# Gate and up projections as seven block products (Strassen), with the weight sums formed in device memory

## The chip, the cores and the metric

One NeuronCore of a Trainium2 chip runs the whole program. The metric is device time in microseconds for one launch, lower is better. Engines: PE (TensorE) multiplies, ACT (ScalarE), DVE (VectorE) and POOL (GpSimd) work element by element, SP issues DMAs.

## The reference

One layer of a hybrid decoder on 2048 prompt tokens and 8 sample tokens, width 1024, all in float32: RMSNorm, a combined input projection (sparse attention, gated DeltaNet, Mamba-2), cross-attention, and a gated convolutional feed-forward part. The change concerns the last one:

```python
# D_MODEL = 1024, D_FF = 2816, FFN_CONV = 3
# SiLU(dwconv3_causal(x W_gate)) * (x W_up), then W_down
g, u = x @ w_gate, x @ w_up            # (tokens, 2816) each
act = silu(causal_conv(g, state, conv_w)) * u
y = act @ w_down
```

The last two columns of `g` before the convolution are an output too (the new convolution state), for the prompt and for each sample.

## The kernel before

There are NTOK = 2056 tokens (padded to 17 tiles of 128). Activations stand feature-major: `hn` is [128, 8, tokens], the 1024 features in 8 k-tiles of 128. The 2816 columns of gate and of up are FT = 22 tiles of 128.

A float32 product is made of three passes at the reduced type float32r: each operand is split into a high part (rounded) and a low part (the rest), and `split_matmul` multiplies high by high, high by low and low by high into one PSUM bank. One pass is a weight load of 128x128 and a matmul of up to 512 columns.

The stages follow one another, with a barrier of all engines between them: norm and token-major projection, feature projection (`stage_feature_projection`, L357), indexer, scan, attention, mix (output projection and cross-attention), gate and up (`stage_ffn_up`, L2910), down (`stage_ffn_down`, L3099).

**Feature projection** goes over FM = 21 weight tiles of 512 KB. SP loads tile t when the products of tile t - 2 are done; POOL splits it (L164 high part, L166 low part, in `split_weights`); PE multiplies it with all tokens in five chunks of 412 (the last 408). The first 14 tiles get a convolution on DVE (L472 to L478) and a SiLU on ACT and are stored; the last 7 are stored raw and once more as two halves, and ACT's copy of the next tile (L434) waits for the store of the halves. POOL does nothing else in this stage.

**Gate and up** goes over the 22 column tiles. For each, 1 MB of weights (gate and up side by side) is loaded when the tile before the last is done, POOL splits it (L2993, L2995), and PE makes for each of the five chunks of tokens the gate and then the up product, 8 k-tiles x 3 passes = 24 matmuls each. ACT copies both out of PSUM (L3009); when all chunks are out, DVE convolves 2048 and 8 columns (L3048 to L3053), ACT applies SiLU (L3013), DVE multiplies with up (L3058), and SP stores 1.1 MB of `act` (L2945). At the start, ACT (L3019) and DVE (L3037) split the activations, chunk by chunk. Work on an engine runs in the order of its program; semaphores tie the engines.

**Down** reuses the memory of `hn` (`DownFirst`) for its weights and for `act`, so SP loads them when the last gate and up product is done; ACT and DVE split them again, and PE starts when the first tile's parts exist. A tile of 128 tokens is 120 matmuls of 512 columns in three passes (L3172 to L3174) and 4 plain ones (L3182).

## Time and profile before

| | us |
|---|---|
| Runs (3) | 4111.66, 4114.5, 4136.44 |
| Median | 4114.5 |
| Span of the profiled execution (first to last instruction) | 4109.2 |
| PE busy in the span | 3789.1 |
| DVE, ACT, POOL busy | 1947.1, 1667.5, 622.2 |
| Mean granted TensorE clock | 0.951 |

The profiled execution has no separate device time on record; its span stands 2.5 us below the fastest of the three runs and 5.3 below their median. Of the stages, feature projection takes about 473 us of the span, gate and up about 990, down about 530. Busy time of an engine is the sum of its instructions' durations; where they overlap, as PE's do, the share says that there was no gap, not how fast the engine went. The granted clock is 1.00 for the full 2.4 GHz and 0.50 for 1.2 GHz.

### The profile page before, as it was taken

The page shows a single profiled execution, that of the slowest core. Times are in us where ns is not written, and L with a number is a line of the kernel's source. Part 1 is how long each engine was busy: PE and PEld are TensorE (multiplying, and loading weights), DVE is VectorE, ACT ScalarE, POOL GpSimd, SP SyncE. Part 2 cuts the span into 40 slices and gives each one's busy share as a digit, 9 for nine tenths or more (in the row PEclk, how much of TensorE's full clock was granted, in tenths as well). Part 3 has the DMA queues.
Part 4 walks back from the last instruction along what each step waited for, and adds up shares of the span by engine and source line. Part 5 has one row for each costly group of instructions (what it writes and reads, how often), then busy time and mean ns, then how long its engine had stood idle before and what let it go on. Part 6 is the DMA issues. An engine that isn't in the chain of part 4 may idle for free. (4 is left out here: it accounts for less than half of the span.)

```text
span 4109.2 us, 53978 instructions
## 1 busy us (share of the span) xinstructions
PE 3789.1 (92%) x20439; PEld 3231.6 (79%) x20439; DVE 1947.1 (47%) x3131; ACT 1667.5 (41%) x2860; POOL 622.2 (15%) x395
## 2 busy tenths in 40 slices
PE   8999999696888888699799997999999999799999
PEld 7889999444877877588555555999999999777777
DVE  3235541695898888698377544211211221321111
ACT  5532122596999999465322333111111111311111
POOL 0012221002344443000023000121121112000000
PEclk9999999776999999799999997999999999899999
DMA  3221224501111111510344321111111111422222
GB/s 116 93 72 64 77 92 174 122 8 43 43 34 39 46 35 35 136 45 27 130 134 121 121 73 54 40 46 42 42 63 42 42 62 43 164 80 86 85 73 66
DMA packets 200902, 299.18 MB, mean 73 GB/s; under 512 B 27868, under 2 KB 160660, under 8 KB 188284
## 3 DMA queue, kind: packets, MB, share of 16 engines
q1 hardware_dynamic: 198380, 296.69, 22.2%
q8 instruction: 109, 1.79, 0.2%
q14 instruction: 77, 0.63, 0.0%
q10 hardware_dynamic: 2336, 0.07, 0.0%
HBM read 193.96 MB, written 103.47 MB: 72 GB/s over the span
## 5 line engine op out<-in xcount | busy, mean ns | idle before, releaser
L1830 ACT ACTIVATE sn_junk<-sc_score,sl_nfb 128x768 bf16<-128x768 f32 (+11 forms) x384 | 551.1, 1438 | 1.2 <-DVE sl_nfb L1810 0.9
L3048 DVE TENSOR_SCALAR fu_acc<-fu_raw,fu_extra 128x2048 f32<-128x2048 f32 x22 | 28.3, 1286 | 746.2 <-ACT fu_up L3009 746.2
L156 PE MATMUL fu_p_g<-fu_hn_hi,fu_w_hi 128*128 128x412 f32 (+1 forms) x880 | 307.4, 349 | 11.4 <-DVE fu_w_lo L3041 11.4
L156 PE MATMUL fu_p_g<-fu_hn_hi,fu_w_lo 128*128 128x412 f32 (+1 forms) x880 | 309.6, 352 | 0.0
L156 PE MATMUL fu_p_u<-fu_hn_hi,fu_w_lo 128*128 128x412 f32 (+1 forms) x880 | 308.7, 351 | 0.0
L156 PE MATMUL fu_p_g<-all_hn_lo,fu_w_hi 128*128 128x412 f32 (+1 forms) x880 | 308.2, 350 | 0.0
L156 PE MATMUL fu_p_u<-all_hn_lo,fu_w_hi 128*128 128x412 f32 (+1 forms) x880 | 306.9, 349 | 0.0
L156 PE MATMUL fu_p_u<-fu_hn_hi,fu_w_hi 128*128 128x412 f32 (+1 forms) x880 | 306.2, 348 | 0.0
L156 PE MATMUL fp_p_o<-fp_hn_hi,h_w_hi 128*128 128x412 f32 (+1 forms) x840 | 294.6, 351 | 8.8 <-DVE h_hn_lo L464 8.8
L3172 PE MATMUL fd_p_o<-fd_w_hi,fd_a_hi 128*128 128x512 f32 x680 | 271.9, 400 | 26.2 <-DVE all_hn_lo L3245 26.2
L156 PE MATMUL fp_p_o<-fp_hn_hi,h_w_lo 128*128 128x412 f32 (+1 forms) x840 | 293.8, 350 | 0.0
L156 PE MATMUL fp_p_o<-h_hn_lo,h_w_hi 128*128 128x412 f32 (+1 forms) x840 | 293.3, 349 | 0.0
L2711 PE MATMUL mc_p_mix<-wt_w_out,mc_mix 128*128 128x512 f32 x544 | 256.3, 612 | 24.4 <-DMA wt_w_out<-in_w_out 10.1
L3174 PE MATMUL fd_p_o<-fd_w_hi,all_hn_lo 128*128 128x512 f32 x680 | 265.2, 390 | 0.0
L2711 PEld LDWEIGHTS mc_p_mix<-wt_w_out,mc_mix 128*128 128x128 f32 x544 | 100.0, 194 | 136.1 <-issue 129.2
L3009 ACT ACTIVATE fu_up<-fu_p_u 128x412 f32<-128x412 f32 (+1 forms) x110 | 56.5, 514 | 352.0 <-PE fu_p_u L156 352.0
L434 ACT ACTIVATE fp_raw<-fp_p_o 128x412 f32<-128x412 f32 (+1 forms) x105 | 53.8, 512 | 353.0 <-PE fp_p_o L156 288.8
L3009 ACT ACTIVATE fu_raw<-fu_p_g 128x412 f32<-128x412 f32 (+1 forms) x110 | 56.7, 515 | 332.6 <-PE fu_p_g L156 280.3
L2993 POOL TENSOR_TENSOR fu_w_hi<-fu_w,fu_one 128x2048 fp32r<-128x2048 f32 x21 | 75.6, 3601 | 762.6 <-DMA fu_w<-in_w_gu 738.9
L156 PEld LDWEIGHTS fu_p_g<-fu_hn_hi,fu_w_hi 128*128 128x128 f32 x880 | 166.1, 189 | 12.1 <-DVE fu_w_lo L3041 11.8
L3172 PEld LDWEIGHTS fd_p_o<-fd_w_hi,fd_a_hi 128*128 128x128 f32 x680 | 128.1, 188 | 56.3 <-issue 30.3
L156 PEld LDWEIGHTS fu_p_g<-all_hn_lo,fu_w_hi 128*128 128x128 f32 x880 | 166.1, 189 | 1.9
(496 smaller groups left out, 8739.3 us busy)
## 6 DMA issues: line engine op xcount, KB each, us to landing
scratch_act<-fu_acc SPq DMA_DIRECT2D x22, 1088.0 KB, 4.9
fu_w<-in_w_gu SPq DMA_DIRECT2D x22, 1024.0 KB, 6.8
all_hn<-scratch_act SPq DMA_DIRECT2D x34, 640.0 KB, 4.6
scratch_conv<-fp_acc SPq DMA_DIRECT2D x14, 1028.0 KB, 3.9
scratch_halves<-fp_acc_lo SPq DMA_DIRECT2D x14, 1024.0 KB, 7.4
h_w<-in_w_fm SPq DMA_DIRECT2D x21, 512.0 KB, 3.6
scratch_tm<-h_out SPq DMA_DIRECT2D x17, 524.0 KB, 2.9
np_x<-in_x SPq DMA_DIRECT2D x17, 512.0 KB, 3.8
```

The lines of the kernel that those rows point to most:

```text
L156: last = pe.matmul(out, a, b, start=k == 0, stop=k == n - 1)
L434: act.activation(raw[:, i.u, 3 + at:3 + at + n], ps[:, c, 0:n], ACT.Copy).then_inc(c_raw, 1)
L1830: act.activation(self.junk[0:p, j % 2, 0:w], src, ACT.Sign, bias=self.nfb[0:p, n:n + 1].bitcast(F32), accum_out=self.cnt[0:p, n:n + 1]).th ...
L2711: last = pe.matmul(p_mix[:, c], mix[:, t % 2, k], wo[:, k, bass.ts(c, CHUNK)], start=k == 0, stop=k == KT - 1)
L2993: pool.tensor_tensor(hi, a, one[:].broadcast_to([P, 2 * G]), ALU.mult).then_inc(c_split, 1)
L3009: act.activation(dst, bank[:, 0:n], ACT.Copy).then_inc(c_cp, 1)
L3048: dve.tensor_scalar(a, raw[:, 2:2 + SEQ], taps(i.t, 2), None, ALU.mult)
L3172: pe.matmul(ps[:, t % 2, c], a_hi[:, j % RING, i], w_hi[u][:, i, n], start=f == 0, stop=False)
L3174: last = pe.matmul(ps[:, t % 2, c], a_lo[:, j % RING, i], w_hi[u][:, i, n], start=False, stop=False)
```

## The change

The product of the 1024-wide activations with gate and up is seen as a 2x2 block product: the weights are four quarters (A11, A12 gate, A21, A22 up, each 512 features x 2816 columns: first or second half of the features), the tokens are cut in pairs of blocks. Seven products of sums of blocks replace eight products (Strassen's scheme in Winograd's form). The tokens are taken in three spans of 2 x 344, 2 x 344 and 2 x 340; a unit is one span and one column tile, so there are 3 x 22 = 66 units, each with seven products of 4 k-tiles x 3 passes = 12 matmuls, in seven PSUM banks.

- **Weights.** Three quarters are used as they are, four sums (S1 to S4) are formed once, in a new array `w_sum` in device memory, by POOL's DMA queue during feature projection: two copies ahead of tile 2's split, two accumulating DMAs ahead of tile 6's, a copy, an accumulation, a copy and an accumulation ahead of tiles 9, 12, 15 and 18. Ahead of each step POOL waits for all earlier ones. Seven pieces of 256 KB are loaded for each unit.
- **Moving operands.** For each span the two halves of the features at two halves of the tokens give four differences on DVE, seven high parts on ACT and seven low parts on DVE (three) and POOL (four).
- **Outputs.** The first product is copied out by ACT; DVE makes seven sums and differences (`join`) of PSUM banks and memory, which give gate and up of both halves. Convolution, SiLU and the product with up run per unit; the two columns that a span hands to the next stand in `tail`, which is stored once at the end.
- **Weight splits.** ACT makes all high parts, POOL the low part of the first three weights, DVE those of the other four.
- **Down's first loads** (`begin`) are issued in the third unit of the last span instead of after the last product, with the rest weights and the first residual tile among them.

```diff
-                turns(pool, 2, FM, lambda i: split_weights(pool, N, i))
+                steps = sorted(Halves.SUM_STEPS) + [FM]
+                for lo, hi in zip(steps, steps[1:]):
+                    Halves.sum_step(pool, A, N["c_sum"], lo)
+                    turns(pool, lo, hi, lambda i: split_weights(pool, N, i))
...
+class Halves:
+    SPANS = [(0, 344), (688, 344), (1376, 340)]
+    A11, A12, A21, A22 = range(4)
+    S2, S1, S3, S4 = range(4)
+    ORDER = 7
+    GROUPS = [(0, 3), (3, 2), (5, 2)]
+    SOURCE = [("w_quarter", A11), ("w_quarter", A12), ("w_sum", S2), ("w_sum", S1), ("w_sum", S3),
+              ("w_quarter", A22), ("w_sum", S4)]
+    SUM_STEPS = {2: [(S1, "w_quarter", A21, False), (S3, "w_quarter", A21, False)],
+                 6: [(S1, "w_quarter", A22, True), (S3, "w_quarter", A11, True)],
+                 9: [(S2, "w_sum", S1, False)],
+                 12: [(S2, "w_quarter", A11, True)],
+                 15: [(S4, "w_sum", S2, False)],
+                 18: [(S4, "w_quarter", A12, True)]}
+    @staticmethod
+    def tokens(p, half):
+        at, n = Halves.SPANS[p]
+        return slice(at + half * n, at + half * n + n)
+    @staticmethod
+    def sum_step(pool, A, c_sum, t):
+        if t not in Halves.SUM_STEPS:
+            return
+        before = sum(len(v) for k, v in Halves.SUM_STEPS.items() if k < t)
+        wait(pool, c_sum, 16 * before)
+        rows = lambda ap: ap.rearrange("f p n -> (f p n)").rearrange("(r c) -> r c", c=2048)
+        for to, of, n, add in Halves.SUM_STEPS[t]:
+            dst, src = rows(A["w_sum"][to]), rows(A[of][n])
+            if add:
+                pool.dma_start(dst, src, accum_op=ALU.add, max_dma_last_dim=8192).then_inc(c_sum, 16)
+            else:
+                pool.dma_start(dst, src).then_inc(c_sum, 16)
...
+        H, HK, O = Halves.SPANS[0][1], KT // 2, Halves.ORDER
+        G = HK * P
+        LAST = len(Halves.SPANS) - 1
+        UNITS = len(Halves.SPANS) * FT
+        val, v_lo = s.sb_twin("v", [P, O, HK, H])
+        v_hi = s.sb("v_hi", [P, O, HK, H], F32R)
+        w0, w1, w2 = s.sb("w0", [P, 2, 3, G]), s.sb("w1", [P, 2, G]), s.sb("w2", [P, 2, G])
+        w_hi, w_lo = s.sb("w_hi", [P, O, G], F32R), s.sb("w_lo", [P, O, G], F32R)
...
+                def load_0(i):
+                    if i < UNITS:
+                        wait(sp, c_lo[0], i - 1)
+                        load(i, 0, c_w0[i % 2])
...
+                    sp.dma_start(A["act"][f, :, at:at + wide], acc[:, 0:wide]).then_inc(c_store, 16)
+                sp.wait_ge(c_sum, 16 * sum(len(v) for v in Halves.SUM_STEPS.values()))
+                load_0(0)
+                load_1(0)
+                load_2(0)
+                load_0(1)
                 sp.dma_start(extra[:], A["ffn_extra"]).then_inc(c_extra, 16)
-                turns(sp, 1, 4, body)
-                turns(sp, 4, FT, body)
-                sp.wait_ge(c_mm, 2 * NCH * FT)
-                sp.wait_ge(c_store, 16 * (FT - 2))
-                F.load_w(sp, A, 0)
-                F.load_a(sp, A, 0)
-                F.load_w(sp, A, 1)
-                F.load_w(sp, A, 2)
-                F.load_w(sp, A, 3)
-                store(Turn(FT // 2 - 1, 1))
-                sp.wait_ge(c_store, 16 * FT)
-                sp.wait_ge(c_tail, 16 * FT)
+                for i in range(UNITS):
+                    load_1(i + 1)
+                    load_0(i + 2)
+                    if i == UNITS - FT + 2:
+                        sp.wait_ge(c_vdve, 3 * len(Halves.SPANS))
+                        sp.wait_ge(c_vpool, 4 * len(Halves.SPANS))
+                        F.begin(sp, A)
+                    if i:
+                        store(i - 1)
+                    load_2(i + 1)
...
+                def product(i, o):
+                    n = span(i)[1]
+                    split_matmul(pe, ps[o][:, 0:n], [(w_hi[:, o, bass.ts(k, P)], w_lo[:, o, bass.ts(k, P)], v_hi[:, o, k, 0:n],
+                                                      v_lo[:, o, k, 0:n]) for k in range(HK)]).then_inc(c_prod, 1)
+                for i in range(UNITS):
+                    p, f, u = unit(i)
+                    before = 7 * (i - 1)
+                    pe.wait_ge(c_lo[0], i + 1)
+                    if opens(i):
+                        pe.wait_ge(c_vdve, 3 * p + 1)
+                    wait(pe, c_ea, i)
+                    product(i, 0)
+                    if opens(i):
+                        pe.wait_ge(c_vdve, 3 * p + 2)
+                    wait(pe, c_ed, before + 2)
+                    product(i, 1)
+                    if opens(i):
+                        pe.wait_ge(c_vpool, 4 * p + 2)
+                    product(i, 2)
+                    pe.wait_ge(c_lo[1], i + 1)
+                    wait(pe, c_ed, before + 5)
+                    product(i, 3)
+                    if opens(i):
+                        pe.wait_ge(c_vpool, 4 * p + 3)
+                    product(i, 4)
+                    pe.wait_ge(c_lo[2], i + 1)
+                    if opens(i):
+                        pe.wait_ge(c_vpool, 4 * p + 4)
+                    wait(pe, c_ed, before + 6)
+                    product(i, 5)
+                    if opens(i):
+                        pe.wait_ge(c_vdve, 3 * p + 3)
+                    wait(pe, c_ed, before + 7)
+                    product(i, 6)
...
+                def low(i):
+                    pool.wait_ge(c_hi[0], i + 1)
+                    pool.tensor_tensor(low_of(0), factors(i, 0), high_of(0).bitcast(F32), ALU.subtract).then_inc(c_lo[0], 1)
...
+                    low(i)
+                    if opens(i):
+                        p = i // FT
+                        pool.wait_ge(c_tsum, 4 * p + 2)
+                        moving_low(p, 3)
+                        pool.wait_ge(c_tsum, 4 * p + 3)
+                        moving_low(p, 2)
+                        moving_low(p, 4)
+                        moving_low(p, 5)
...
+                def high_0(i):
+                    if i < UNITS:
+                        act.wait_ge(c_w0[i % 2], 48 * (i // 2 + 1))
+                        wait(act, c_prod, O * (i - 1) + 3)
+                        act.activation(high_of(0), factors(i, 0), ACT.Copy).then_inc(c_hi[0], 1)
...
+                act.wait_ge(c_zero, 1)
+                for i in range(-1, UNITS):
+                    p = (i + 1) // FT
+                    if i >= 0:
+                        high_2(i)
+                        carry_in(i)
+                        first(i)
+                        if opens(i):
+                            moving_high(i // FT, 6)
+                    if closes(i):
+                        moving_high(p, 0)
+                        moving_high(p, 1)
+                    if i >= 1:
+                        carry_out(i - 1)
+                        silu(i - 1)
+                    high_0(i + 1)
+                    high_1(i + 1)
+                    if closes(i):
+                        moving_high(p, 3)
+                        moving_high(p, 2)
+                        moving_high(p, 5)
+                        moving_high(p, 4)
...
+                def join(i, o, a, b, dst, op):
+                    dve.wait_ge(c_prod, O * i + o + 1)
+                    dve.tensor_tensor(dst, a, b, op).then_inc(c_ed, 1)
+                def outputs(i):
+                    u, n = i % 2, span(i)[1]
+                    return raw[:, u, 2:2 + n], raw[:, u, 2 + n:2 + 2 * n], up[:, 0:n], up[:, n:2 * n], u3[:, 0:n]
+                def joins_6_2(i):
+                    g1, g2 = outputs(i)[0:2]
+                    q = [ps[o][:, 0:span(i)[1]] for o in range(O)]
+                    dve.wait_ge(c_ea, i + 1)
+                    join(i, 2, q[2], g1, g2, ALU.subtract)
+                    join(i, 1, q[1], g1, g1, ALU.add)
+                def joins_7_5(i):
+                    g1, g2, u1, u2, t = outputs(i)
+                    q = [ps[o][:, 0:span(i)[1]] for o in range(O)]
+                    dve.wait_ge(c_ed, 7 * i + 1)
+                    join(i, 4, g2, q[4], t, ALU.subtract)
+                    dve.wait_ge(c_ed, 7 * i + 3)
+                    join(i, 3, q[3], t, u2, ALU.add)
+                    join(i, 3, q[3], g2, g2, ALU.add)
+                def join_4(i):
+                    u1, t = outputs(i)[2], outputs(i)[4]
+                    join(i, 5, ps[5][:, 0:span(i)[1]], t, u1, ALU.add)
+                def join_3(i):
+                    g2 = outputs(i)[1]
+                    dve.wait_ge(c_ed, 7 * i + 5)
+                    join(i, 6, ps[6][:, 0:span(i)[1]], g2, g2, ALU.subtract)
...
+                def conv(i):
+                    p, f, u = unit(i)
+                    link = Link(dve, c_dve, 2 * i)
+                    n = 2 * span(i)[1]
+                    end = p == LAST
+                    m = n - NB if end else n
+                    dve.wait_ge(c_ed, 7 * i + 7)
+                    wait(dve, c_store, 16 * i)
+                    if end and opens(i):
...
                 dve.wait_ge(c_extra, 16)
-                turns(dve, 0, 2, both)
-                turns(dve, 2, FT, both)
+                for i in range(-1, UNITS):
+                    p = (i + 1) // FT
+                    if i >= 0:
+                        joins_6_2(i)
+                        low(i, 2)
+                    if i >= 1:
+                        mul(i - 1)
+                    if i >= 0 and opens(i):
+                        moving_low(i // FT, 6, 1, 1)
+                    if closes(i):
+                        moving_low(p, 0, 0, 0)
+                        moving_low(p, 1, 1, 0)
+                    if i >= 0:
+                        joins_7_5(i)
+                    if closes(i):
+                        moving_sum(p, 3, quarter(p, 0, 1), quarter(p, 0, 0))
+                    if i >= 0:
+                        join_4(i)
+                    if i + 1 < UNITS:
+                        low(i + 1, 1)
+                    if closes(i):
+                        n = Halves.SPANS[p][1]
+                        dve.wait_ge(c_tsum, 4 * p + 1)
+                        moving_sum(p, 2, quarter(p, 1, 1), val[:, 3, :, 0:n])
+                        dve.wait_ge(c_tsum, 4 * p + 2)
+                        moving_sum(p, 5, quarter(p, 1, 0), val[:, 2, :, 0:n])
+                    if i >= 0:
+                        join_3(i)
+                    if closes(i):
+                        moving_sum(p, 4, quarter(p, 1, 1), quarter(p, 0, 1))
+                    if i >= 0:
+                        conv(i)
+                mul(UNITS - 1)
...
+    def begin(self, sp, A):
+        for g in range(4):
+            self.load_w(sp, A, g)
+        for j in range(2):
+            self.load_a(sp, A, j)
+        sp.dma_start(self.w_rest, A["w_down"][:, self.S:FT]).then_inc(self.c_rest, 16)
+        sp.dma_start(self.x, A["x2"][0]).then_inc(self.c_x, 16)
...
+            "w_sum": (4, FT, P, KT // 2 * P)}
...
-    wg = _np.zeros((FT, P, 2 * D), f)
+    wg = _np.zeros((2, 2, FT, P, D // 2), f)
+        wg[i] = L[n].reshape(2, KT // 2, P, FT, P).transpose(0, 3, 2, 1, 4).reshape(2, FT, P, D // 2)
```

## Rows read from the trace of the kernel before

**Rows 1.** The page, part 1: busy us, share of the span, instructions.

```profile
PE 3789.1 (92%) x20439; PEld 3231.6 (79%) x20439; DVE 1947.1 (47%) x3131; ACT 1667.5 (41%) x2860; POOL 622.2 (15%) x395
```

**Rows 2.** Table by stretches: us, then busy us and instructions per engine, clock, DMA.

```profile
258.00:731.00 473.00, 472.22 (x2517) 470.41 (x2518) 211.59 (x151) 106.40 (x155) 91.46 (x38) 1.00 0.25 93
...
2571.00:3540.00 969.00, 969.00 (x5183) 964.50 (x5183) 187.37 (x149) 150.60 (x238) 172.82 (x42) 1.00 0.13 46
```

**Rows 3.** Timeline, PE and ACT: start us, duration us, instruction, idle before and releaser.

```profile
2551.92 2.95 ACT L3019 ACTIVATE fu_hn_hi<-all_hn 128x3296 fp32r<-128x3296 f32 x1 [5.19 <-PEq L137]
...
2560.98 0.71 PE L156 MATMUL fu_p_g<-fu_hn_hi,fu_w_hi 128*128 128x412 f32 x1 [11.44 <-DVE fu_w_lo L3041]
...
2562.86 0.55 PE L156 MATMUL fu_p_g<-fu_hn_hi,fu_w_lo 128*128 128x412 f32 x1
...
3577.26 0.77 PE L3172 MATMUL fd_p_o<-fd_w_hi,fd_a_hi 128*128 128x512 f32 x1 [26.19 <-DVE all_hn_lo L3245]
...
3584.83 0.39 PE L3172 MATMUL fd_p_o<-fd_w_hi,fd_a_hi 128*128 128x512 f32 x1
...
3586.87 0.39 PE L3172 MATMUL fd_p_o<-fd_w_hi,fd_a_hi 128*128 128x512 f32 x1
```

**Rows 4.** Groups by shape: count, busy us, mean ns, idle before and what ended it.

```profile
L3058 DVE TENSOR_TENSOR fu_acc<-fu_acc,fu_up 128x2056 f32<-128x2056 f32 x22 | 50.6, 2300 | 43.8 <-ACT fu_acc L3013 43.8
...
L3052 DVE SCALAR_TENSOR_TENSOR fu_acc<-fu_raw,fu_extra,fu_acc 128x2048 f32<-128x2048 f32 x44 | 103.5, 2351 | 5.9 <-DVE fu_acc L3049 0.2
...
L3048 DVE TENSOR_SCALAR fu_acc<-fu_raw,fu_extra 128x2048 f32<-128x2048 f32 x22 | 28.3, 1286 | 746.2 <-ACT fu_up L3009 746.2
...
L3037 DVE TENSOR_TENSOR all_hn_lo<-all_hn,fu_hn_hi 128x3296 fp32r<-128x3296 f32 x4 | 14.2, 3589 | 3.3 <-ACT fu_hn_hi L3019 3.3
...
L2995 POOL TENSOR_TENSOR fu_w_lo<-fu_w,fu_w_hi 128x2048 fp32r<-128x2048 f32 x21 | 97.2, 4629 | 1.6
...
L1001 DVE TENSOR_TENSOR sn_X<-sn_p_la,cs_masks 128x512 f32<-128x512 f32 x96 | 65.8, 685 | 34.1 <-PE sn_p_la L1328 28.0 <-PE sn_p_lb L1348 5.9
...
L247 ACT ACTIVATE np_hi<-np_hT 128x1024 fp32r<-128x1024 f32 x17 | 17.8, 1046 | 7.7 <-DVE np_hT L294 7.7
...
L166 POOL TENSOR_TENSOR h_w_lo<-h_w,h_w_hi 128x1024 fp32r<-128x1024 f32 x21 | 50.2, 2391 | 1.6
```

**Rows 5.** Timeline, DVE and POOL, in feature projection (tile 9's split).

```profile
444.72 1.86 DVE L478 SCALAR_TENSOR_TENSOR fp_acc<-fp_extra,fp_acc 128x8 f32<-128x8 f32 x1
...
446.72 4.45 DVE L477 SCALAR_TENSOR_TENSOR fp_acc<-fp_raw,fp_extra,fp_acc 128x2048 f32<-128x2048 f32 x1
...
443.88 2.67 POOL L164 TENSOR_TENSOR h_w_hi<-h_w,h_one 128x1024 fp32r<-128x1024 f32 x1 [17.19 <-DMA h_w<-in_w_fm]
...
446.63 2.39 POOL L166 TENSOR_TENSOR h_w_lo<-h_w,h_w_hi 128x1024 fp32r<-128x1024 f32 x1
```

**Rows 6.** Timeline, DVE, SP's queue and ACT, between gate and up and down.

```profile
3560.54 2.30 DVE L3058 TENSOR_TENSOR fu_acc<-fu_acc,fu_up 128x2056 f32<-128x2056 f32 x1 [1.98 <-ACT fu_acc L3013]
...
3562.87 0.35 SPq L2945 DMA_DIRECT2D scratch_act<-fu_acc  x1
...
3571.89 1.28 ACT L3188 ACT_TABLE_LOAD   x1 [11.38 <-PEq L137]
```

**Rows 7.** Table by stretches, and DMA issues: count, KB each, us to landing.

```profile
3572.00:3586.00 14.00, 8.74 (x33) 7.16 (x34) 11.53 (x11) 13.99 (x15) 0.00 (x0) 0.71 0.94 372
...
fu_w<-in_w_gu SPq DMA_DIRECT2D x22, 1024.0 KB, 6.8
...
out_kept_ffn<-in_old_ffn SPq DMA_DIRECT2D x1, 88.0 KB, 2.3
```

**Rows 8.** Timeline, POOL and ACT, in feature projection (tiles 5, 11 and 16).

```profile
356.90 2.39 POOL L166 TENSOR_TENSOR h_w_lo<-h_w,h_w_hi 128x1024 fp32r<-128x1024 f32 x1
...
491.50 2.39 POOL L166 TENSOR_TENSOR h_w_lo<-h_w,h_w_hi 128x1024 fp32r<-128x1024 f32 x1
...
631.50 0.52 ACT L434 ACTIVATE fp_raw<-fp_p_o 128x412 f32<-128x412 f32 x1 [10.73 <-DMA scratch_halves<-fp_acc_lo]
```

249 lines of the change are left out of this document (132 added, 117 removed).

## The prediction

> **What bounds the kernel now.** The busy shares come first [rows 1]: TensorE is busy 92% of the span. The table by stretches [rows 2] shows the two stages of the change. In feature projection PE is busy for 472.2 of 473 us, in the gate and up stage for all of 969 us, at a granted clock of 1.00, with 5183 matmuls in 969 us: 187.0 ns from start to start. The 349 ns shown for one matmul overlap, so pitches are counted here. DVE, ACT and POOL are at 15 to 20% there and DMA at 0.13. So PE's matmul count times its pitch is the stage, and the question is whether the new work beside it stays beside it. The stage runs from the first matmul at 2561.0 to 3551.1, since the next one starts at 3577.26 after 26.19 idle [rows 3]: 990.1 us.
>
> **PE's work.** Removed: 22 tiles x 5 chunks x 2 x 24 = 5280 matmuls of 411 columns on average. Added: 66 units x 7 products x 12 = 5544, 3696 of 344 columns and 1848 of 340. For the pitch I have two points: 187.0 at 411.2 columns and (3586.87 - 3584.83)/9 = 226.7 at 512 [rows 2, 3], so 0.394 ns a column. That gives 160.5 at 344 and 158.9 at 340. The bounds are 159 (a slope of 1/2.4 ns) and 187, if something other than columns set the pitch; I take 160.5, since the two rows lie on a line with the clock's slope. 3696 x 0.1605 + 1848 x 0.1589 = 886.8 us; 990.1 - 886.8 = **103 us less**. A unit is then 13.48 us, a product 1.93. The saving is 10%, not the eighth that seven products for eight give, because a matmul has some 16 ns that don't shrink with its columns.
>
> The Trainium skill (TensorE: Matmul & The Clock Gate, Back-to-back issue gap) gives N/2.4 + 2.5 ns for an isolated matmul. The trace disagrees: 173.8 would stand where 187.0 is measured. By the page 344 columns would take 145.8 and the stage some 80 us less; the measured pitches decide.
>
> **A unit beside PE.** Durations [rows 4], in us. DVE on SBUF pairs runs 2056 elements in 2.30 and 3296 in 3.59: 1024 in 1.23, 1376 in 1.59, 688 in 0.88. A join of 344 reads PSUM; from 512 in 0.685 I take 0.5. The convolution is about 0.48 + 2 x 0.86 + 0.3 of links = 2.5. DVE then has 7 x 0.5 + 2 x 1.23 + 2.5 + 0.88 = 9.3 of 13.48. ACT, at 1024 in 1.05 and 3296 in 2.95: two high parts of 1024, one of 1536 (1.4), one copy, one SiLU, two tiny copies, 5.3. POOL subtracts 1024 in 2.39 and 2048 in 4.63: 1536 in 3.5.
>
> But DVE and POOL exclude each other [rows 5]: an 8-element DVE instruction that started at 444.72 beside a POOL one took 1.86, until POOL's ended at 446.55; the next, 2.35 alone, took 4.45. The PSUM joins are not held: of the 96 of L1001 the mean stays 0.685 although POOL works in that stage. So DVE needs up to 9.3 + 3.5 = 12.8, still under 13.48 (in the last span the 8-column pieces add 0.4: 13.2 to 13.3). I walked a unit: DVE starts its joins when product 2 ends (5.8), has the low part that product 5 needs at 8.2 against 9.6, loses 3.5 to POOL, and ends the convolution 5.3 into the next unit, 0.5 before it is needed. **0 us**, bounds 0 and 46 (0.7 a unit).
>
> DMA: 1.84 MB of weights and 0.35 of act a unit, 162 GB/s, against 372 GB/s at a share of 0.94, so 396 at full use [rows 7]. The last pair of weights is issued behind the act store on SP, behind the product with up, at about 13; two loads of 256 KB at that rate and some 2 us land 3.5 into the next unit. ACT's high part can then be 2 us late before DVE needs it. Hidden, and what would come late next is product 5.
>
> **Start of the stage.** ACT could begin at 2551.92 [rows 3]; 9.1 us to the first matmul before. Now DVE waits for the taps, which SP issues as eleventh DMA: 2.6 MB at 396 GB/s is 6.6, plus issue and latency about 2562. Then DVE forms two low parts, three differences and a fourth, and POOL its weight part and four low parts of 1376 (3.16 each), excluding each other. Products 0 and 1 run from 2563.7 at the half clock (0.38 a matmul, 1.88 for five in rows 3), product 2 waits for POOL's second moving low part at about 2579, product 5 for the fourth at 2585. Unit 0 ends at 2591 where 2561.0 + 13.5 = 2574.5 is counted: **+17**, bounds +8 and +22.
>
> **Two changes of span.** Unit 21 (and 43) carries four differences and three low parts on DVE (7 x 1.59 = 11.1), seven high parts on ACT (1.25 each), four low parts on POOL (12.6). DVE's queue is in order, so the differences stand behind joins that wait for products 4 and 5. Product 2 of the next unit needs two of POOL's parts, which come at 28 to 30 from the start of the closing unit instead of 17.3; product 5 waits for the fourth and for the weight low part behind it. The next unit ends 15 to 19 late: **+34** for both, bounds 16 (POOL and DVE not excluding each other) and 50. What lies behind these waits on DVE, the convolution, is late too, but PE doesn't need it for a unit.
>
> **Down's loads.** In unit 46 SP issues 8.1 MB at once, 20.5 us at 396 GB/s, ahead of the act store of 45 and the last pair of weights of 47. DVE's convolution of 46 waits for that store, then product 5 of 47 for DVE: **+6**, bounds 2 and 12.
>
> **End of the stage.** Before, 3551.1 to the end of the product with up at 3562.84, then the store and the next stage's first ACT work at 3571.89 [rows 6]: the store went in behind 5.9 MB of loads. Now the tail work is on 680 columns, 6 us instead of 11.8, and the loads are long done, but the tails go out as 2816 pieces of 40 B behind the store. **-10**, bounds -14 and -3. The 5.3 us from there to the first matmul stay.
>
> **The sums in feature projection.** Eight DMAs of 22 x 128 x 512 x 4 = 5.77 MB from POOL's queue, four copying, four accumulating. A tile is 472.2/21 = 22.5 us. POOL issues steps 6's two accumulations after its split of tile 5 at 359.3, and waits for them before its split of tile 9, which PE needs at 258.8 + 9 x 22.5 = 461.3, so POOL at 456.3: 97 us [rows 5, 8]. The single accumulation of step 12 has from 493.9 to 591 as well. With x us for one, PE stalls 2x - 97 at tile 9 and x - 97 at tile 15; the last one delays nobody. x isn't in the trace. Low bound: 5.77 MB at 396 GB/s, 14.6. High bound, the only transfer within device memory: 88 KB in 2.3 us [rows 7], 39 GB/s, 147 us. I take twice the low one, 29 us, since size and not latency rules 5.77 MB and an accumulation reads twice: no stall. ACT's wait for the halves store leaves about 10 us a tile [rows 8]; shared DMA engines eat part of it: **+5**, bounds 0 and 20. POOL's own time to issue is covered by 17 us of idle before each split [rows 5].
>
> The Trainium skill (Collectives: The Full Stack, The bandwidth ceiling: the fold count and why AG ≠ RS ≠ AR) says that a reducing transfer puts two read descriptors where a copy has one, and runs at half its rate. No run here shows it; by it x would be 29.
>
> **Sum.** -103 + 17 + 34 + 6 - 10 + 5 = **-51**. The profiled execution's span is 4109.2, its median run 4114.5, so 5.3 lie around it: 4109.2 - 51 + 5.3 = 4063.5, **4064 us**.
>
> **Rivals.**
> *Accumulations too slow (slower).* POOL stands in front of PE at tile 9. Up to x = 49 nothing; at x = 74 the stall is 51 and the gain is gone; beyond 95 it is over 1% slower. At x = 120: 143 + 23, 4230 us. For it: the 39 GB/s row. Against: that row is all latency. 0.13. Between 49 and 95 it ends within 1%, at x = 69 at 4105: 0.12.
> *Span changes and start nearly hidden.* If the queues interleave better than my walk, 16 + 8 instead of 51: 4037. For it: I guessed who wins each turn. 0.15.
> *DVE with POOL becomes the unit's bound.* 0.5 us of slack; 0.7 more a unit is 46: 4110. For it: 12.8 leaves out semaphore latencies. 0.08.
> *Pitch by the isolated gap.* Matmuls at 146 ns, 80 less: 3984. Both measured widths speak against it: 0.02. It is the rule of the page named above.
>
> **Numbers.** The forecast has 0.50, and 4040 to 4090 as its own range. About 1% (41 us, below 4073 or above 4156) is what a measurement here can tell from no change. Of the forecast 0.32 lies below 4073; with 0.15 and 0.02, faster is 0.49. Same is 0.18 + 0.12 + 0.08 = 0.38, slower 0.13. The range runs from 4025, under the hidden case, to 4135, over the moderate accumulations.
>
> **What would show it.** Matmul pitch of 160 in steady units, with PE at 1.00 and no gap at product 5; gaps of 8 to 13 before product 2 of units 22 and 44 with POOL as releaser; the first product near 2563.7; the PE idle at tile 9 of feature projection zero, and the accumulations' landing times; the gap to the down stage near 16. Wrong would be a pitch above 165, a wait in every unit, or feature projection longer than 480 us.

## The result and the profile after

The changed kernel takes 4095.97 us (median of 13 executions, 4072.64 to 4103.72) against 4116.01 for the kernel before (13 executions, 4107.86 to 4140.58). The ratio is 0.9939, with a 95% interval of 0.9917 to 0.9961: 20 us less where I forecast 51, a gain that is there but under 1%. The profiled execution took 4100.84 us, span 4098.6, against 4109.2.

The table by stretches of the changed kernel, one line a stage from its first matmul to its last (two lines, 14.40 and 20.00 us, are gaps between stages): window, us, then busy us and instructions of PE, PEld, DVE, ACT and POOL, granted clock, DMA share, GB/s.

```profile
258.70:740.00 481.30, 475.95 (x2520) 473.18 (x2520) 187.74 (x150) 105.16 (x155) 92.08 (x44) 0.99 0.61 184
...
973.00:1704.70 731.70, 616.76 (x4448) 550.85 (x4448) 605.39 (x1329) 640.57 (x1002) 287.02 (x271) 0.91 0.13 38
...
2585.20:2599.60 14.40, 0.07 (x2) 0.07 (x1) 3.07 (x4) 5.02 (x4) 3.42 (x1) 0.50 0.56 199
2599.60:3546.30 946.70, 887.57 (x5544) 884.17 (x5544) 812.42 (x937) 341.22 (x456) 298.59 (x77) 0.97 0.48 160
3546.30:3566.30 20.00, 0.04 (x1) 0.07 (x1) 7.07 (x12) 6.26 (x8) 0.00 (x0) 0.58 0.38 109
```

The same stretch of the kernel before, for the scan alone:

```profile
964.90:1670.80 705.90, 600.44 (x4448) 537.09 (x4448) 603.48 (x1329) 640.91 (x1002) 287.50 (x271) 0.93 0.14 39
```

Read from first matmul to first matmul of the next stage, after less before is: feature projection +8.6, indexer -0.4, **scan +26.0**, attention +3.5, mix with the gap behind it +1.0, gate and up with the gap behind it -49.6, down +0.4. These add to -10.5, the difference of the spans. In the stage that was changed, the terms of the forecast (-103 + 17 + 34 + 6 - 10) give -56; its start was counted there, and 2.9 us of it stand in the gap behind mix, so -46.7 is to be set beside it. Attention's +3.5 need not be part of the change: that stage takes 305.7 us before and in e14, and 310.0, 309.1 and 309.8 in e12, e13 and e15, which have nothing of the change in them. What makes it 4 us longer in some executions is not shown. The large miss is the scan: the same instructions (4448 matmuls, and DVE, ACT and POOL busy within 2 us of before) take 26 us longer, with a granted clock of 0.91 for 0.93.

### The profile page after: what moved, and what is told of

It is laid out like the page before. It is cut to its first block and busy times, and to the rows that moved or that the text cites. A ratio compares the mean times of both kernels' runs of the same rounds, so it can differ in the third digit from the quotient of the medians.

```text
span 4098.6 us, 55854 instructions
## 1 busy us (share of the span) xinstructions
PE 3707.4 (90%) x20703; PEld 3151.2 (77%) x20703; DVE 2532.9 (62%) x3916; ACT 1843.7 (45%) x3073; POOL 752.7 (18%) x438
## 5 line engine op out<-in xcount | busy, mean ns | idle before, releaser
L156 PE MATMUL fu_p_m<-fu_v_hi,fu_w_hi 128*128 128x344 f32 (+1 forms) x1848 | 596.1, 323 | 73.4 <-POOL fu_v_lo L3101 33.1
L156 PE MATMUL fu_p_m<-fu_v_hi,fu_w_lo 128*128 128x344 f32 (+1 forms) x1848 | 596.5, 323 | 0.0
L156 PE MATMUL fu_p_m<-fu_v_lo,fu_w_hi 128*128 128x344 f32 (+1 forms) x1848 | 595.7, 322 | 0.0
L3096 POOL TENSOR_TENSOR fu_w_lo<-fu_w,fu_w_hi 128x1536 fp32r<-128x1536 f32 x66 | 255.1, 3865 | 897.2 <-ACT fu_w_hi L3121 897.2
L156 PEld LDWEIGHTS fu_p_m<-fu_v_hi,fu_w_hi 128*128 128x128 f32 x1848 | 352.4, 191 | 76.9 <-POOL fu_v_lo L3101 33.9
L156 PEld LDWEIGHTS fu_p_m<-fu_v_lo,fu_w_hi 128*128 128x128 f32 x1848 | 352.5, 191 | 0.0
L156 PEld LDWEIGHTS fu_p_m<-fu_v_hi,fu_w_lo 128*128 128x128 f32 x1848 | 352.3, 191 | 0.0
L3271 DVE TENSOR_TENSOR fu_acc<-fu_acc,fu_up 128x688 f32<-128x688 f32 (+1 forms) x66 | 222.7, 3374 | 0.9 <-ACT fu_acc L3166 0.9
L3203 DVE TENSOR_TENSOR fu_raw<-fu_p_m,fu_raw 128x344 f32<-128x344 f32 (+1 forms) x264 | 128.7, 508 | 89.7 <-PE fu_p_m L156 87.5
L156 PEld LDWEIGHTS fp_p_o<-fp_hn_hi,h_w_hi 128*128 128x128 f32 x840 | 159.0, 189 | 14.7 <-issue 8.9
## 6 DMA issues: line engine op xcount, KB each, us to landing
scratch_w_sum<-scratch_w_sum POOLq DMA_DIRECT2D x2, 5632.0 KB, 21.1
```

The source lines that it names most:

```text
L156: last = pe.matmul(out, a, b, start=k == 0, stop=k == n - 1)
L3096: pool.tensor_tensor(low_of(0), factors(i, 0), high_of(0).bitcast(F32), ALU.subtract).then_inc(c_lo[0], 1)
L3203: dve.tensor_tensor(dst, a, b, op).then_inc(c_ed, 1)
L3271: dve.tensor_tensor(acc[:, 0:m], acc[:, 0:m], up[:, 0:m], ALU.mult).then_inc(c_mul, 1)
```

## The scan has two rhythms

Stretches of the changed kernel's scan, one block of 44.4 us and then the parts of the next, same columns:

```profile
1078.30:1122.70 44.40, 38.15 (x279) 34.27 (x279) 38.29 (x84) 40.23 (x64) 18.09 (x18) 0.92 0.14 40
1122.70:1129.50 6.80, 6.80 (x34) 6.46 (x35) 3.38 (x8) 5.32 (x12) 3.63 (x3) 0.50 0.00 0
1129.50:1167.00 37.50, 31.27 (x246) 27.71 (x246) 34.59 (x76) 34.80 (x52) 14.33 (x15) 1.00 0.17 47
1167.00:1173.80 6.80, 6.78 (x33) 6.46 (x34) 3.49 (x8) 5.44 (x12) 3.74 (x3) 0.50 0.00 0
```

A block is the scan's work on one tile of 128 tokens. The clock is at 1.2 GHz for 6.8 us and at 2.4 GHz for the other 37.5, again and again: 15 such stretches, 44.4 us apart, and each of the blocks between them takes 44.4 us. Before, the clock records show one stretch of 6.8 and one of 3.4 us in every two or three blocks, and blocks take 41.2 to 42.9 us. What PE did just before it fell, in its timeline (start us, duration us, instruction, idle before and releaser):

```profile
1163.08 1.06 PE L1351 MATMUL sn_p_lb<-sn_TT,sn_X 128*128 128x128 f32 x8
1165.23 0.63 PE L1321 MATMUL sn_p_c<-cs_masks,sn_Am 128*128 128x128 f32 x4 [1.09 <-DVE sn_Am L1044]
1165.69 0.38 PE L1395 MATMUL sn_p_m<-cs_masks,sn_osb 128*128 128x128 f32 x2
1167.02 1.19 PE L1351 MATMUL sn_p_lb<-sn_TT,sn_X 128*128 128x128 f32 x4 [0.95 <-DVE sn_TT L1012]
```

Two pauses on DVE, 1.09 and 0.95 us, with 0.85 us of matmuls between them; the clock falls at 1167.0, at the end of the second. The same two pauses stand ahead of 14 of the 15 falls (ahead of the first they are 2.2 and 1.2 us). The half clock makes the block longer, and in this rhythm each block's pauses stand where the last one's stood against the fall before.

The pair of pauses alone does not bring a fall. In the kernel before, the same two pauses stand in most blocks with the clock at 1.00, and it falls at another pair, 11 us earlier in the block:

```profile
1228.68 0.37 PE L1310 MATMUL sn_p_c<-sn_qk 64*128 64x128 f32 x1 [1.18 <-DVE sn_kv L1022]
...
1231.35 1.73 PE L1342 MATMUL sn_p_la<-sn_X,sn_TT 128*128 128x128 f32 x8 [1.40 <-DVE sn_X L1001]
...
1231.80:1238.60 6.80, 6.80 (x34) 6.80 (x33) 6.46 (x17) 6.80 (x10) 2.38 (x4) 0.50 0.08 22
```

The changed kernel has that pair too (1.18 and 1.40 us, ahead of 1155.9 and 1158.5, say), in the stretch 1129.5 to 1167.0 at 1.00. So each block has at least two places where the clock can fall, and which of them it uses, if any, differs between the two rhythms; what decides it is not shown.

The rhythm also shows in the times. The 98 executions of the kernel before that were timed in this study fall into two groups with nothing between: 63 from 4103.9 to 4120.9 (median 4113.0) and 35 from 4134.6 to 4146.4 (4138.1). The changed kernel's 19 (13, and 6 of e1) do the same: 6 from 4072.6 to 4081.0 (4076.9) and 13 from 4095.1 to 4105.2 (4100.8). The slow group stands 24 to 25 us above the fast one. Group against group the change is worth -36 and -37 us, and the median hides 16 of them because 13 of 19 fall into the slow group instead of 35 of 98.

My first theory (A) was that the rhythm depends on how the scan's pauses meet the clock grant, and the change only shifts the odds; the rival (B) that the change slows the scan itself, by its transfers or its place in memory. The expectations below count the scan up to an earlier point (701.9 and 727.6); the stretch shown here gives 705.9 and 731.7.

## Experiments

**e1, the changed kernel again**, no edit.

> The changed kernel once more, unaltered. In its first profile the scan stage, whose code is identical, took 727.6 us against 701.9 before, and each of its blocks showed a stretch of 6.8 us at granted clock 0.5, 44.4 us apart, where before a block took 42.3 us on average. Theory A (the scan has two rhythms and how it meets the chip's clock grant decides which; the change only makes the slow one more frequent): the times fall into two groups some 23 us apart, around 4077 and 4100 us, with mean clock 0.939 to 0.940 in the fast ones and 0.936 to 0.937 in the slow ones. Theory B (the change itself slows the scan, by its transfers or where its data lie): every execution pays the 25 us, no execution comes under about 4090 us. Of each theory: the ratio to the kernel before lies within 0.992 to 0.996.

Measured: 4096.64 us median of 6; four at 4095.2 to 4105.2, two at 4074.9 and 4079.4. Its profiled execution (4095.2) has the 44.4 us blocks. Ratio 0.9908 (0.9874 to 0.9943), a little below the interval expected. Theory B's "every execution pays" falls.

**e2, the sums alone**, added to the kernel before:

```diff
+                steps = sorted(Halves.SUM_STEPS) + [FM]
+                for lo, hi in zip(steps, steps[1:]):
+                    Halves.sum_step(pool, A, N["c_sum"], lo)
+                    turns(pool, lo, hi, lambda i: split_weights(pool, N, i))
...
+                sp.wait_ge(F.c_sum, 16 * sum(len(v) for v in Halves.SUM_STEPS.values()))
                 load(Turn(0, 0))
```

> The kernel before, with the eight transfers of the weight sums added in the feature projection, where the change puts them; the gate and up stage is the old one, reads the old weights, and starts only when the sums are complete. It prices the sums alone. Both theories: feature projection longer by 8 us (the matmul pause that ends the chain there grows from about 0 to 5 us), gate and up stage unchanged at 990 us. Theory A (clock rhythm, set by the phase in which the scan is entered): the scan takes either about 702 or about 727 us, now this and now that, so in all +8 or +33 us, and the times of one kernel show both groups. Theory B (the sums in device memory slow the scan): the scan takes 727 us in every execution, +33 us throughout, about 4148 us.

Measured: 12 executions, 10 from 4139.1 to 4150.8 and 2 at 4122.4 and 4126.9. In the profiled one (4148.6) feature projection took 481.2 us (+8.2), gate and up 990.1 (unchanged), the scan 731.4. Both forms occur, as A has it, but the slow one in 10 of 12.

**e3, no sums**: the eight transfers left out, quarter blocks read in their place (so the feed-forward output is not computed).

```diff
-                    Halves.sum_step(pool, A, N["c_sum"], lo)
...
-                sp.wait_ge(c_sum, 16 * sum(len(v) for v in Halves.SUM_STEPS.values()))
...
+    SOURCE = [("w_quarter", A11), ("w_quarter", A12), ("w_quarter", A11), ("w_quarter", A21), ("w_quarter", A22),
+              ("w_quarter", A22), ("w_quarter", A21)]
```

> The changed kernel without the eight transfers that form the weight sums; its seven products read quarter blocks in their place, with the same number of bytes, so that the sums, and with them the output of the feed-forward part, are left out. Both theories: feature projection back to 473 us (-8 us), gate and up stage 946.7 us as in the changed kernel. Theory A (clock rhythm): the scan still has both forms, and executions with the slow one stand at about 4091 us, those with the fast one at about 4067 us. Theory B (the sums' transfers slow the scan): the scan is at 702 us in every execution, all of them near 4067 us.

Measured: 4067.5 to 4070.2 in five executions, 4089.1 in one. Feature projection 472.8, gate and up 947.4, scan 708.2 in the profiled one. The sums' own price is 8 us; the slow form exists without them (1 of 6).

**e4, the kernel before with two reorderings of PE in the scan**, nothing added:

```diff
-                        ssd_rows(t)
+                        ssd_rows(t, 1)
                         level_y(t, 1)
...
-                        ssd_h(t)
                         level_x(t, 5)
+                        ssd_h(t)
...
                         flip_out(t - 1)
+                    if nxt:
+                        ssd_rows(t + 1, 0)
                     if here:
                         level_yt(t, 6)
```

> The kernel before with two reorderings on TensorE in the scan alone, and nothing added: half of the decay rows' matmuls of the next block (4 of 8 heads, about 1.07 us at full clock) move into the pause of 0.94 us ahead of the last transposed product of the level, and the state's matmuls (0.9 us) move behind the fifth level's, into the pause of 1.18 us ahead of the key products. Theory A: the granted clock falls when two pauses come close behind each other (1.09 and 0.94 us within 3.4 us in the changed kernel's profile, 1.18 and 1.40 in the one before), so with one of each pair filled it no longer falls or falls seldom: granted clock in the scan above 0.98 instead of 0.95, a block below 41 us instead of 42.3, scan under 680 us, total about 4085 us or less, and no two groups of times. Theory B: the clock in the scan is not set by these pauses; only the filled pauses themselves are won, at most 1 us a block, 16 us, and low-clock stretches remain.

Measured: 4094.47 us, all six within 4090.7 to 4095.1, ratio 0.9914 (0.9888 to 0.994). Two lines of the table by stretches, the whole scan and one block:

```profile
965.00:1652.10 687.10, 589.44 (x4448) 522.08 (x4448) 602.31 (x1329) 640.62 (x1002) 287.99 (x271) 0.95 0.14 40
1329.70:1370.50 40.80, 35.18 (x281) 31.18 (x279) 37.88 (x84) 39.99 (x64) 18.07 (x18) 1.00 0.15 43
```

Ten of the 14 steady blocks take 40.8 us at full clock, and the two groups of times are gone. Theory A's mechanism is shown for the slow rhythm: one of its two neighbouring pauses filled, the clock no longer falls there and the slow group is gone. Its numbers were too good: 687 us and a mean clock of 0.95, not under 680 and over 0.98. The clock still falls in four blocks (41.8 to 43.0 us long), three times at the other pair, which e4 leaves as it was (1.20 and 1.40 us), and the scan's start and its last 12.8 us run at the half clock as before. The pause of 0.94 us is gone and the one ahead of the key products is not, so by the trace it is the rows' reordering that worked; no run has it alone. It also shows theory B's half: a block at full clock takes 40.8 us where the fastest of before take 41.2.

**e5, the same two reorderings in the changed kernel.**

> The changed kernel with the same two reorderings of the scan that stood in e4. The scan of e4 took 687.1 us, its six times lie within 4.4 us (4090.7 to 4095.1) and its granted clock no longer falls in every block. Beside e4 this run gives the change's own price without the scan's two rhythms. Theory A (what the change is worth is the sum of the other stages: feature projection +8.2, attention +3.8, mix -1.9, start of the stage +2.9, stage -43.4, end -6.2, together -37): about 4057 us, one group of times, the scan within 3 us of e4's. Theory B (the changed kernel slows the scan by itself): the scan stays 10 us or more above e4's 687, total 4070 us or more. Were the forecast's -51 right for the rest, it would be 4043 us.

Measured: 4054.96 us, 4050.7 to 4059.6; scan 684.1 us, 3.0 below e4's; against e4 **-39.5 us**. That is the price of the change with the scan's rhythm out of it: -37 was the sum of the stages, and the forecast's -51 is 11.5 too much. The two runs stood on different chips, on which the fast group of the kernel before has medians of 4113.3 and 4111.6, so some 2 us of it are open. Theory B falls.

**e6, down's first loads spread** over units 46 to 59:

```diff
-                        F.begin(sp, A)
                     if i:
                         store(i - 1)
                     load_2(i + 1)
+                    F.begin(sp, A, i - (UNITS - FT + 2))
```

> As e5, with one thing more: the first loads of the down projection (8 transfers) are no longer issued in one go in unit 46 but one at a time, each behind the unit's own store and third weight load, over units 46 to 59. In the changed kernel unit 47 took 28.9 us against 13.06 for its neighbours, +15.9, where the forecast had +6. Theory A (the unit's own store and weight pieces queue behind the burst, 21.0 us for the pieces): unit 47 at 13 to 15 us, stage shorter by 14 to 16 us, total 14 to 16 under e5. Theory B (the bytes cost the same wherever they lie, since every unit's pieces have little slack): the cost spreads over the units, total within 4 us of e5.

Measured: 4039.97 us, -15.0 against e5. Unit 47 takes 13.06 us as its neighbours do, and no other unit got longer. What it removes stands in the changed kernel's waits from 3285 to 3310 (engine, line, releaser: us, times, longest):

```profile
ACT fu_w_hi L3132 <- DMA fu_w<-scratch_w_sum: 21.0, 1, 21.0
DVE fu_acc L3259 <- DMA scratch_act<-fu_acc: 15.1, 1, 15.1
...
PE fu_p_m L156 <- DVE fu_w_lo L3199: 12.8, 1, 12.8
```

Theory A: the loads' bytes cost nothing, their coming in one go 16 us. Where the time goes stands in SP's own rows of the changed kernel:

```profile
3275.39 11.84 SPq L3346 DMA_DIRECT2D all_hn<-scratch_act  x2
...
3291.34 0.43 SPq L3030 DMA_DIRECT2D scratch_act<-fu_acc  x1
```

The burst begins at 3273.28, and SP comes to the store of unit 45 only 18.1 us later, and to the last weight pieces of unit 47 right behind it, at 3291.8 and 3292.3. The store lands another 8.1 us on, at 3299.4, and only then do DVE's convolution and, behind it, the low part that product 5 needs begin.

**e7, the four moving low parts on DVE** and not on POOL (PE then waits for all four ahead of product 4):

```diff
                         moving_sum(p, 2, quarter(p, 1, 1), val[:, 3, :, 0:n])
+                        low_of_sum(p, 3)
...
                         moving_sum(p, 5, quarter(p, 1, 0), val[:, 2, :, 0:n])
+                        low_of_sum(p, 2)
...
                         moving_sum(p, 4, quarter(p, 1, 1), quarter(p, 0, 1))
+                        low_of_sum(p, 5)
+                        low_of_sum(p, 4)
```

> As e5, with one thing more: the low parts of the four summed moving blocks (128x1376 each) are taken on DVE and not on POOL, four at the start and four at each span change. On POOL the four took 16.0 us, and DVE's passes beside them stretched: one conv pair 7.43 us against 1.90 otherwise, one low 4.85, one sum 4.05 against 1.58. Theory A (the two engines hold each other up, so the span change costs 22 us by the time in which POOL runs): a low on DVE takes about 1.6 us, conv stays at 1.9, the pause of 12.4 us ahead of product 2 falls below 7, each span change costs 10 to 16 us and not 22, the opening unit likewise, in all 15 to 30 us less than e5. Theory B (DVE is full at the span change anyway, POOL took work off it): DVE's queue gets longer by 4 x 1.6 us and more, the pause moves to products 4 and 5, total as e5 or up to 15 us more.

Measured: 4037.44 us, -17.5 against e5. POOL's and DVE's timelines at the first span change of the changed kernel, and PE's next product:

```profile
2914.39 16.01 POOL L3101 TENSOR_TENSOR fu_v_lo<-fu_v,fu_v_hi 128x1376 fp32r<-128x1376 f32 x4 [9.78 <-DVE fu_v L3243]
...
2916.28 4.05 DVE L3243 TENSOR_TENSOR fu_v<-all_hn 128x1376 f32<-128x1376 f32 x1
2920.26 3.41 DVE L3259 TENSOR_SCALAR fu_acc<-fu_raw,fu_extra 128x688 f32<-128x688 f32 x1
2923.70 7.43 DVE L3261 SCALAR_TENSOR_TENSOR fu_acc<-fu_raw,fu_extra,fu_acc 128x688 f32<-128x688 f32 x2
...
2923.34 0.66 PE L156 MATMUL fu_p_m<-fu_v_hi,fu_w_hi 128*128 128x344 f32 x1 [12.38 <-POOL fu_v_lo L3101]
```

and of e7 at the same place:

```profile
2850.47 6.40 DVE L3226 TENSOR_TENSOR fu_v_lo<-all_hn,fu_v_hi 128x1376 fp32r<-128x1376 f32 x2
...
2869.18 3.15 DVE L3232 TENSOR_TENSOR fu_v_lo<-fu_v,fu_v_hi 128x1376 fp32r<-128x1376 f32 x2
2872.25 0.57 DVE L3254 TENSOR_SCALAR fu_acc<-fu_raw,fu_extra 128x688 f32<-128x688 f32 x1
2872.85 1.90 DVE L3256 SCALAR_TENSOR_TENSOR fu_acc<-fu_raw,fu_extra,fu_acc 128x688 f32<-128x688 f32 x2
...
2867.39 0.66 PE L156 MATMUL fu_p_m<-fu_v_hi,fu_w_hi 128*128 128x344 f32 x1 [7.84 <-DVE fu_v_lo L3232]
```

A low part takes DVE 1.58 us and POOL 4.00, and DVE is slowed meanwhile: 7.43 against 1.90 us for the same two instructions. All seven low parts on one engine are faster than shared over two. The opening unit fell from 29.4 to 22.3 us, the units after a change from 34.5 and 34.1 to 30.5 and 30.3. The pause fell to 7.8, not below 7, and the unit behind a change is still 17 us too long, above the 10 to 16 expected: DVE has no idle time from 2850 to 2884 and is now the bound, theory B's half. The stage got 15.2 us shorter, 7.1 of them in its first unit. The 6.40 us for two parts that should take 3.16 lie beside POOL's weight low part.

**e9, the sums in the attention stage** (POOL does nothing else there).

```diff
+            @block.gpsimd
+            def _(pool):
+                for t in sorted(Halves.SUM_STEPS):
+                    Halves.sum_step(pool, A, c_sum, t)
```

> As e5, with one thing more: the eight transfers of the weight sums are issued by POOL in the attention stage, where it has nothing else, and not between the weight splits of the feature projection. Theory A (in the feature projection the sums delay that stage's own stores and loads; the attention stage has slack for 46 MB): feature projection back from 481 to 473 us, attention within 2 us of e5, total 7 to 9 us under e5. Theory B (46 MB cost the same in either place, since attention's loads queue behind them): attention longer by 5 us or more, total within 3 us of e5 or above it.

Measured: 4194.36 us, +139 against e5. Both theories were far off: feature projection is back at 473.3 us, but attention takes 428.2 for 309.9 and starts 30 us late. The waits of that stage:

```profile
PE at_p_l L2009 <- DMA at_v<-scratch_tm: 60.6, 1, 60.6
...
PE at_p_l L2009 <- DMA at_q_lo<-scratch_halves: 47.2, 3, 23.6
...
PE at_p_o L2035 <- DMA at_v<-in_w_xv: 46.6, 1, 46.6
```

That stage's mean DMA share, 0.24, said nothing about the moments at which PE waits for a load.

**e10, e5, e6 and e7 together**, and the wait for the taps moved behind DVE's first passes.

> Scan reorderings, spread loads of the down projection and low parts on DVE together (e5, e6 and e7 in one), and DVE's wait for the convolution taps moved from ahead of the stage's first pass to its first convolution. Theory A (the three are separate terms that add): e5's 4055 less 15 (e6), less 17.5 (e7), less 2 to 3 for the taps, since the gap at the start of the stage was 14.3 us in the changed kernel against 11.4 before: 4019 to 4021 us, 3% under the kernel before in its slower group. Theory B (they are covers of one another: with the low parts on DVE, what DVE does in unit 47 and at the span changes collides): 4030 us or more.

Measured: 4021.3 us (4015.2 to 4022.5), ratio 0.9743 (0.9712 to 0.9775). The three terms add, as theory A has it: units 0, 22, 44 and 47 take 18.4, 29.5, 30.0 and 13.1 us, the stage 910.8, the gap ahead of it 12.2. It is the fastest kernel here, 95 us under the 4116 of before; the scan's reorderings are some 22 of that (e4).

**e11, e10 with the sums in the indexer.**

> As e10, with the eight transfers of the sums issued by POOL in the indexer stage, where it has nothing else (that stage moves 9.5 MB in 210 us, and after its first third next to nothing). In the attention stage the same move cost 139 us, because that stage's own value, key and query loads queued behind 46 MB. Theory A (transfers cost where they stand ahead of loads that a matmul waits for, nothing elsewhere): the indexer's first loads, in its first 60 us, wait for the first two copies, up to 21 us, and the feature projection gets its 8 us back; total from 8 us less to 15 us more than e10. Theory B (any stage but the feature projection is held up for the length of the sums, about 175 us, less its slack): 50 us or more over e10.

Measured: 4164.39 us, +143 against e10. The indexer took 323.4 us for 207.3, PE waiting 121.4 us for its keys, and the gap before it 57.2 for 16.5. Theory B, and worse than it priced. In feature projection, beside PE's split products, the same transfers cost 8 us. I put that down to PE's being the bound there, with a load ahead in hand; no run tests the reason by itself.

**Why the slow rhythm comes more often with the sums: e12, e13, e14, e16.** These were to put a pure delay, idle writes on POOL and a barrier, ahead of the indexer; e12 to e14 in the kernel before, e16 in the changed one. A fifth, with 18 writes, was the counterpart of e14 at e13's distance.

```diff
+        with Scope(nc, "dl") as dl:
+            idle, c_idle = dl.sb("idle", [P, 1024]), dl.sem("idle")
+            with nc.Block() as block:
...
+                    for n in range(8):
...
+                        pool.memset(idle[:], 0.0).then_inc(c_idle, 1)
```

> The kernel before with eight idle POOL writes (about 1.0 us each by the trace's 576-element one at 0.58 us) and a barrier between the feature projection and the indexer, and nothing else: everything behind them starts some 10 us later. Open is why the scan's slow rhythm is more frequent in some kernels: 21 of 52 executions of the kernel before, 13 of 19 of the changed one, 10 of 12 with the sums alone, 1 of 6 without the sums. Theory A (the time at which the scan is entered decides; the sums do it by their 8 us): the share of the slow rhythm here is unlike 21 of 52, 5 or 6 of 6 or 0 of 6, with nothing of the change in the kernel. Theory A' (each execution draws its phase anew, whatever lies ahead of the scan): 2 or 3 of 6. Theory B (the sums' transfers bring the slow rhythm): at most 3 of 6. In all theories times stand at the two groups of before, 4113.6 and 4137.5, plus the delay.

> As e12 with 20 writes for 8, some 12 us later still. Theory A: a share of the slow rhythm that differs from e12's as well as from 21 of 52 in one of the two runs at least. Theory A': 2 or 3 of 6 again. The spread between fast and slow rhythm stays 22 to 25 us in every theory.

> As e12 with 7 writes for 8, so that the scan is entered 1.0 us earlier than there, at about 973.2 us after the start, which is where the kernels with the sums enter it (972.98 in the changed kernel, 973.3 with the sums alone; 974.2 in e12, 964.9 before). Nothing of the change is in it. Theory A (the time of entry against the chip's clock grant decides, to below one microsecond, and the sums bring the slow rhythm only by that time): most executions slow, 8 or more of 12, as in e2 (10 of 12), where e12 had 1 of 12. Theory B (the sums' transfers bring it by something else): 0 to 3 of 12, as in e12 and e13.

> The changed kernel, all of it, with two idle writes of 1 us and a barrier ahead of the indexer: 2.4 us of pure delay, the scan entered at about 975.4 us. Theory A: the slow rhythm becomes rare, at most 3 of 12 where the changed kernel had 13 of 19, and the median falls by some 20 us, from 4096 to about 4079, through an added delay. Theory B: the sums are in it, so the share stays near 13 of 19 and the median is 4098 or more.

Measured, executions in the slow group: e12 1 of 12 (median 4125.1), e13 1 of 12 (4134.5), e14 0 of 12 (4120.4; profiled scan entered at 972.6), the one with 18 writes 2 of 12 where theory A wanted 8 or more (4136.5), e16 0 of 6 (4079.1, 4070.1 to 4083.0). In e16 theory A's numbers came: with 2.4 us of delay the changed kernel is 17 us faster at the median, with all sums in it; at the changed kernel's own odds, 13 of 19, none in six has a chance of 0.1%. In e14 they did not: the profiled execution entered the scan 0.4 us from the changed kernel's 973.0, and no execution was in the slow group.

But the delay is not all that these five kernels add. In the profile of each, and in no other of the profiles of this study, DVE waits 0.46 to 0.47 us ahead of one small pass of the selection that runs beside the scan, at the same instruction in all five. In e12 to e14 and the one with 18 writes PE's pause behind it grows from 1.09 to 1.46 us. In e12:

```profile
1204.81 0.17 DVE L1840 TENSOR_TENSOR sl_tmp<-sl_cnt,sl_target 128x9 int32<-128x9 f32 x1 [0.47 <-DVE sn_low L1819]
...
1206.77 0.63 PE L1318 MATMUL sn_p_c<-cs_masks,sn_Am 128*128 128x128 f32 x4 [1.46 <-DVE sn_Am L1041]
...
1214.90:1357.30 142.40, 122.73 (x976) 109.86 (x974) 130.04 (x288) 136.38 (x211) 58.71 (x57) 1.00 0.17 48
```

The profiled executions of e12 and of the kernel with 18 writes were in the slow rhythm up to there, with four and five falls 44.4 us apart, and left it in that block; the third row shows e12's clock at 1.00 for the 142 us behind the last of the four. By their times (4123.4 and 4137.7) both are in the fast group. In the profiles of e13, e14 and e16 the rhythm had not begun before that wait. So the rhythm can be left, and both times a pause 0.37 us longer went with it. That the longer pause ends it is argued from these two profiles; no run has it alone. A count of slow times in these five runs is then no count of the executions that entered the rhythm, and they settle neither theory. They also bring a barrier of their own, and no run had the barrier without the writes. **What makes the slow rhythm frequent in the changed kernel and in e2 (23 of 31 executions), and absent in e16 (0 of 6), stays open.** That it is a rhythm of the scan, that it costs 24 to 25 us, and how to break it (e4, e5) is settled.

## Why the forecast was wrong

The direction was right, and so was the mechanism of the stage that was changed; the sum was not. Two steps failed. The first and largest is the one that gave every stage outside the change nothing: the scan, whose code is the same, took 26 us more in the profiled pair, and 16 us of the median are its two rhythms. The second is inside the terms: behind a long pause I let PE go on at full clock. In units 22, 44 and 47 and in feature projection it ran at the half clock for some microseconds after each pause. That cost 4.2, 4.5, 3.1 and 2.9 us (a unit's length less a steady one's and less its pauses; in feature projection half of the 5.7 us run at 1.2 GHz), 14.7 in all, and stands in none of the terms; only the stage's start had it counted. Two rows of the changed kernel, behind the long pauses of units 22 and 47:

```profile
2923.30:2928.40 5.10, 5.05 (x18) 5.06 (x19) 5.03 (x3) 1.10 (x1) 5.10 (x2) 0.51 0.00 0
3304.40:3310.60 6.20, 6.20 (x22) 6.20 (x23) 3.70 (x6) 1.18 (x2) 3.72 (x1) 0.50 0.46 152
```

Without the scan's rhythm, e5 against e4, the change gives -39.5 for -51. That this miss is no larger is luck in part: the pitch came out 16.6 us better than forecast and covers as much of the other terms' misses. Term by term, from the profiled pair:

- **Pitch, -103**: better than forecast. Steady units take 13.25 us at 344 columns and 13.06 at 340, 84 matmuls each: 157.7 and 155.5 ns for 160.5 and 158.9. That is 16.6 us more gain. Two points at 411 and 512 columns [rows 2, 3] gave too flat a line. The Trainium skill's isolated gap (TensorE: Matmul & The Clock Gate, Back-to-back issue gap), 145.8 ns for 344 columns, is 12 ns a matmul below the 157.7 measured; the trace disagrees with it as it did at 411.
- **A unit beside PE, 0**: right. No pause in any steady unit; DVE is busy 110.7 of 132.5 us over ten units, 11.1 a unit: its product with up takes 4.18 us there beside POOL and 0.87 alone, so the exclusion with POOL [rows 5] is real and covered.
- **Start, +17**: +15.4 in unit 0 and +2.9 in the gap ahead, 18.3. First product at 2599.56, 14.33 us of pause for 11.44 [rows 3].
- **Two span changes, +34**: +22.4 and +22.2, 44.6. The pauses are as forecast: 12.4 us ahead of product 2, which starts 30.1 us after the closing unit began (28 to 30 was said), then 1.7 and 3.4, together 17.4, where the unit was to end 15 to 19 late. POOL is the releaser, as said. What was left out is the half clock behind them, 4.2 and 4.5 us. One price in the walk was wrong too: I took POOL's low part at 3.16 us by the rate of [rows 4]. The fastest of the twelve took 3.12, but the four beside DVE took 4.00 each: the exclusion costs both engines, not one. By e7, moving them to DVE wins about 4 us a change.
- **Down's loads, +6**: +15.9. The path was the one forecast, the act store of unit 45, DVE's convolution, product 5 of unit 47, but its size was not: I counted the 20.5 us of the burst's bytes, and the store landed 26.1 us after the burst began (e6), since SP issued it only behind the burst and it took 8.1 us from there. ACT's last weight pieces came 1.3 us later still, so they were late as well, but DVE's queue, with 3.7 us of work ahead of the low part, ended last. The pause is 12.8 us, and 3.1 us of half clock follow. e6 took it all away.
- **End, -10**: -6.2 (26.19 to 20.01). The tails' small pieces behind the last store were underpriced: issued at 3552.00, they took 7.9 us to land, and the next stage begins behind them, at 3560.89.
- **Feature projection, +5**: +8.2 to 8.6, in e2 alone too. The DMA issues of that stage in the changed kernel (KB each, median us to landing):

```profile
scratch_w_sum<-in_w_quarter POOLq DMA_DIRECT2D x4, 5632.0 KB, 36.7
...
scratch_w_sum<-scratch_w_sum POOLq DMA_DIRECT2D x2, 5632.0 KB, 21.1
```

  The first row is the four accumulating transfers (the pair issued together took up to 68.7 us), the second two plain ones. PE did not stall at tile 9, and the rival that had 0.13 was far off. The cost is ACT, which waited 26.1 us for its store at 669.2 where I had counted on some 10 us of slack; PE paused 5.3 us, which is the forecast's +5, and the half clock behind it cost 2.9. The prediction itself called feature projection longer than 480 us a sign of being wrong; it took 481.3. An accumulation issued alone took 35.5 and 37.6 us here and 32.2 in e9, for 21.1 of a plain copy: 1.5 to 1.8 times. By the rule of the Trainium skill (Collectives: The Full Stack, The bandwidth ceiling: the fold count and why AG ≠ RS ≠ AR), which it gives for collectives, a reducing transfer would take twice a plain one's time, 42 us; these runs stay below it, and it changed nothing.
- **The scan, 0**: +26, the term that wasn't there: the first of the two steps that failed. I did not ask whether a stage outside the change can alter its pace; the second figure of the times before (4136.44 beside 4111.66 and 4114.5) and the half-clock records in the scan were both on the page.
